# VectorE's taps of gate and value in turns, sums of a turn apart from its products, and samples' rows in the norm's buffers

**Profile.** One profiled execution on the slowest core, in us unless ns is written; L12 is line 12 of the kernel. 1 busy time (PEld: TensorE's weight loads), 2 busy tenths in 40 slices (PEclk: granted clock), 3 DMA queues, 4 the chain that ended last, 5 costly groups with the idle time before them and its releaser, 6 DMA issues.

```text
span 3669.0 us, 58113 instructions; the slowest of 8 cores (3646.5 to 3669.0 us)
## 1 busy us (share of the span) xinstructions
PE 3040.4 (83%) x18451; PEld 1399.1 (38%) x18776; DVE 2271.4 (62%) x3829; ACT 2210.2 (60%) x4879; POOL 622.4 (17%) x1158
## 2 busy tenths in 40 slices
PE   4586887988888898989897798987889778897896
PEld 2233433434334343433343344433434334343343
DVE  2373572756729476675847478493874838648393
ACT  2473653746547475666666376664856649566483
POOL 1120211212112121212121021210212112021120
PEclk9798998999999999999998899998999999999898
DMA  9997997979989798969978588786878868798684
GB/s 169 159 168 131 163 166 138 163 136 165 170 139 163 137 165 146 159 117 177 157 125 170 101 132 154 124 136 114 132 131 138 136 115 126 122 142 136 113 144 98
DMA packets 225737, 520.72 MB, mean 142 GB/s; under 512 B 28960, under 2 KB 70560, under 8 KB 225312
## 3 DMA queue, kind: packets, MB, share of 16 engines
q0 software_dynamic: 166944, 447.91, 76.7%
q1 hardware_dynamic: 58496, 69.08, 7.2%
HBM read 943.58 MB, written 25.48 MB: 264 GB/s over the span
## 4 chain that ended last, share of the span: by engine, by line
PE 38%; DMA 21%; DVE 15%; ACT 13%; issue 11%; SPq 2%; DVEq 0%; ACTq 0%; POOL 0%; POOLq 0%
PE psum L436 33%; ACT arena L658 11%; DVE arena L1332 7%; DMA gated_rows<-arena 6%; DMA arena<-w_down 4%; DMA arena<-gated_rows 4%; DVE arena L1340 3%; DMA arena<-w_ada 2%; PE psum L444 2%; PE psum L547 2%; ACT L658 2%; DMA arena<-w_in_ga 2%; DMA arena<-w_up 2%; DVE arena L1016 2%; DMA arena<-xp 1%
## 5 line engine op out<-in xcount | busy, mean ns | idle before, releaser
L436 PE MATMUL psum<-arena 128*128 128x512 bf16 (+1 forms) x14385 | 2790.7, 349 | 358.4 <-ACT arena L658 195.9
L436 PEld LDWEIGHTS psum<-arena 128*128 128x128 bf16 x14680 | 1252.7, 100 | 1849.9 <-issue 582.5
L1332 DVE SCALAR_TENSOR_TENSOR arena<-arena 128x512 f32<-128x512 bf16 x1760 | 1081.7, 654 | 227.0 <-ACT arena L658 156.9
L658 ACT ACTIVATE arena<-psum 128x512 bf16<-128x512 f32 (+5 forms) x1792 | 832.0, 539 | 528.4 <-PE psum L436 356.2
L658 ACT ACTIVATE arena<-arena 128x512 f32<-128x512 f32 (+8 forms) x1753 | 838.9, 557 | 445.9 <-DVE arena L1332 170.1
L658 ACT ACTIVATE arena<-psum,arena 128x512 f32<-128x512 f32 (+2 forms) x1236 | 812.0, 690 | 458.0 <-PE psum L436 240.3
L1463 POOL DMA_DIRECT2D arena<-w_up x704 | 379.2, 540 | 1178.0 <-PE psum L436 895.0
L1016 DVE TENSOR_TENSOR arena<-arena 128x1024 f32<-128x1024 f32 x128 | 156.1, 1220 | 451.2 <-ACT arena L658 451.2
L1340 DVE TENSOR_TENSOR arena<-arena 128x512 bf16<-128x512 f32 (+1 forms) x352 | 245.4, 701 | 27.2 <-ACT arena L658 27.2
L984 DVE TENSOR_TENSOR arena<-arena 128x1024 f32<-128x1024 f32 x128 | 154.9, 1222 | 142.2 <-ACT arena L658 142.2
L547 PE MATMUL psum<-arena 128*32 128x512 bf16 (+1 forms) x1920 | 123.8, 420 | 121.8 <-DMA arena<-gated_rows 90.4
(11 more groups left out here) (69 smaller groups left out, 536.5 us busy)
## 6 DMA issues: line engine op xcount, KB each, us to landing
arena<-w_up POOLq DMA_DIRECT2D x704, 256.0 KB, 6.9
arena<-w_down POOLq DMA_DIRECT2D x128, 704.0 KB, 13.5
arena<-w_ada POOLq DMA_DIRECT2D x64, 768.0 KB, 14.4
arena<-w_out POOLq DMA_DIRECT2D x128, 256.0 KB, 5.0
arena<-gated_rows SPq DMA_DIRECT2D x144, 135.0 KB, 9.7
arena<-cconv_cw POOLq DMA_DIRECT2D x16, 768.0 KB, 10.1
arena<-w_in_gb POOLq DMA_DIRECT2D x16, 768.0 KB, 8.8
arena<-w_in_ga POOLq DMA_DIRECT2D x16, 768.0 KB, 10.4
```

The lines of the kernel that those rows point to most:

```text
L436: ins = nc.tensor.matmul(out[:, 0:ncols(seg)], lhsT=lhs(k), rhs=rhs(k), start=(k == 0), stop=(k == nk - 1))
L658: return nc.scalar.activation(out=out, in_=in_, func=func, **kw)
L1332: v.scalar_tensor_tensor(out=dst, in0=U[:, gv, kk:kk + NPC] if seg == "p" else Us[:, gv, :, kk:kk + 4], scalar=wk, in1=dst, op0=ALU.mult, ...
```

**Timings so far.**

- time, median of 3 runs: 3667.8 us (lowest 3665.2)
- profiled execution, own time: 3670.05 us
- its span, slowest core (all cores): 3669.0 us (3646.5 to 3669.0)
- mean granted TensorE clock, by core: 0.944 to 0.948
- TensorE matmul busy: 3040.4 us, 83%
- VectorE busy: 2271.4 us, 62%
- ScalarE busy: 2210.2 us, 60%
- taps of the up-projection on VectorE (L1332): 1081.7 us in 1760 instructions
- TensorE waits for ScalarE ahead of its large matmuls (L436): 195.9 us, 134 times
- TensorE waits for the prompt's rows ahead of the convolution (L547): 90.4 us, 16 times
- TensorE waits for the samples' rows there: 28.3 us, 5 times
- DMA mean over the span: 142 GB/s
- chain that ended last: PE 38%, DMA 21%, DVE 15%, ACT 13%, issue 11%

**Computes.**

```python
h = rms_norm(x, g_mix_pre) * (1 + sc1) + sh1
proj = h @ w_in
u_pool, h_b, bg, cg, a_c, b_c = jnp.split(proj, list(o), axis=-1)
y_a, new_pool = pool_mixer(u_pool, past_pool, pos0, pool_w, pool_scale)
z_b = cg * h_b
conv_b, new_sconv = causal_dwconv(z_b, past_sconv, sconv_w)     # 3 taps
y_b = bg * conv_b
glu = a_c * jax.nn.sigmoid(b_c)
conv_c, new_cconv = causal_dwconv(glu, past_cconv, cconv_w)     # 31 taps
y_c = jax.nn.silu(layer_norm(conv_c + cconv_b, cln_g, cln_b))
mix = jnp.concatenate([y_a, y_b, y_c], axis=-1) @ w_out
x = x + gt1 * rms_norm(mix, g_mix_post)

h = rms_norm(x, g_ffn_pre) * (1 + sc2) + sh2
up = h @ w_up
up_c, new_ffn = causal_dwconv(up, past_ffn, ffn_conv_w)         # 3 taps
gate, val = jnp.split(up_c, 2, axis=-1)
ff = (jax.nn.silu(gate) * val) @ w_down
x = x + gt2 * rms_norm(ff, g_ffn_post)
```

**Patch.** In the up-projection VectorE makes tap 1 of gate and of value and then tap 0 of both, where it made both taps of the gate and then both of the value. `post_two` is split: of a pair of chunks the product comes ahead of `product(j - 1)` and the sum behind it; outside the up-projection the product of a pair comes ahead of the sum of the pair before. For the units with samples, ScalarE makes the first tap of a mixer chunk right behind that chunk's copy; `RPS[0]` moves from `H[0]`'s place to that of the norm's temporaries `TN`, so that SyncE issues the samples' first copies after the mixer's operand is made, and waits for the projection only ahead of the second; the layer norm's temporary moves from `TN[2]` to `TN[3]`.

```diff
-    RPS = [at(hm_lo + i * 2 * 16 * (HC + 4), 2 * 16 * (HC + 4), BF16).rearrange("p (g n) -> p g n", g=4) for i in range(2)]
+    RPS = [at(lo, 2 * 16 * (HC + 4), BF16).rearrange("p (g n) -> p g n", g=4) for lo in (tn_lo, hm_lo)]
...
                 gate("hb", 3 + c, c, AF.Copy)
-                if c:
+                if last:
+                    first_tap(c)
+                elif c:
                     first_tap(c - 1)
-            first_tap(2)
+            if not last:
+                first_tap(2)
...
-        def post_two(u, sub, k, src):
+        def post_scaled(u, sub, k, src):
...
             dve_done.made[("rs_read", n, "p")] = dve_done.value
+
+        def post_summed(u, sub, k, src):
...
             dve.wait_ge(dve_done, ("t", n, k))
...
+        def post_all(u, sub, src):
+            post_scaled(u, sub, 0, src)
+            for k in range(2, KC, 2):
+                post_scaled(u, sub, k, src)
+                post_summed(u, sub, k - 2, src)
+            post_summed(u, sub, KC - 2, src)
...
             else:
                 gated(0)
                 gated(1)
-                convolved(0)
+                tap(0, 1)
+                tap(1, 1)
+                tap(0, 2)
+                tap(1, 2)
+                times_gate(0)
                 gated(2)
-                convolved(1)
-                convolved(2)
+                times_gate(1)
+                tap(2, 1)
+                tap(2, 2)
+                times_gate(2)
...
-                s1, s2, t = ring.of[("ln1", l, q, seg)][:, 0:n], ring.of[("ln2", l, q, seg)][:, 0:n], TN[2][:, 0:n]
+                s1, s2, t = ring.of[("ln1", l, q, seg)][:, 0:n], ring.of[("ln2", l, q, seg)][:, 0:n], TN[3][:, 0:n]
...
             def taps_of(j):
                 U, Us = UPB[j % NUPB]
-                for gv in range(2):
-                    i, ci = 2 * j + gv, j + gv * NPAIR
-                    acc = ACC[j % NACC][:, gv]
-                    for kk in (1, 0):
+
+                for kk in (1, 0):
+                    for gv in range(2):
+                        i, ci = 2 * j + gv, j + gv * NPAIR
+                        acc = ACC[j % NACC][:, gv]
                         wk = pcol(l, "ffn_conv_w", kk * NFC + ci)
...
                 taps_of(j)
+                if P and 1 < j <= 5:
...
+                    post_scaled(P, 1, 2 * (j - 2), FF)
                 if j:
                     product(j - 1)
                 if P and 1 < j <= 5:
-                    if j == 2:
-
-                        dve.wait_ge(act_done, ("h", l, q, 1, KC - 1))
-                        if "s" in segs:
-                            dve.wait_ge(dve_done, ("hs", l, q, 1))
-                    post_two(P, 1, 2 * (j - 2), FF)
+                    post_summed(P, 1, 2 * (j - 2), FF)
...
         def turn(t, M):
 
             segs = segs_of(M[1])
-            for k in range(0, KC, 2):
-                post_two(M, 0, k, MX)
+            post_all(M, 0, MX)
...
-                sp.wait_ge(pe_done, ("bg", l, q, 2, "s"))
+                sp.wait_ge(act_done, ("h", l, q, 0, KC - 1))
+                sp.wait_ge(dve_done, ("hs", l, q, 0))
                 for c in range(3):
+                    if c == 1:
+                        sp.wait_ge(pe_done, ("bg", l, q, 2, "s"))
                     if c == 2:
                         sp.wait_ge(pe_done, ("cv", l, q, 0, "s"))
```

More of the change, by code:

```diff
@@ L1013, in post_two @@
             dve.wait_ge(act_done, ("y", n, k + 1, "p"))
-            to = src if sub and l == DEPTH - 1 else X[s]
             v.tensor_tensor(out=TN2[k // 2 % 2], in0=src["full"][:, k:k + 2, 0:NPC],
@@ L1018, in post_two @@
             dve_done.made[("rs_read", n, "p")] = dve_done.value
+        def post_summed(u, sub, k, src):
+            l, q = u
+            n, s = (l, q, f"post{sub}"), q % 2
             dve.wait_ge(dve_done, ("t", n, k))
+            to = src if sub and l == DEPTH - 1 else X[s]
             v.tensor_tensor(out=to["full"][:, k:k + 2, 0:NPC], in0=X[s]["full"][:, k:k + 2, 0:NPC], in1=TN2[k // 2 % 2], op=ALU.add
@@ L1226, in gated, with tap, times_gate @@
                                   in_=Zs[:, :, HS + 2:HS + 4].rearrange("p b j -> p j b")).then_inc(dve_done.inc(("tail_s", l, c)), 1)
-            def convolved(c):
+            def tap(c, kk):
                 Z, Zs = ZB[c % 2]
[L1231 to L1240, removed]
+                for seg in segs:
+                    if kk == 1:
+                        dve.wait_ge(act_done, ("ca0", l, q, c, seg))
+                    else:
+                        dve.wait_ge(dve_done, ("ca", l, q, c, seg, 1))
+                    dst = CA[c % 2][:, 0:NPC] if seg == "p" else by4(CA[c % 2][:, NPC:NCOL])
+                    v.scalar_tensor_tensor(out=dst, in0=Z[:, kk:kk + NPC] if seg == "p" else Zs[:, :, kk:kk + 4],
+                                           scalar=pcol(l, "sconv_w", kk * 3 + c), in1=dst, op0=ALU.mult, op1=ALU.add
+                                           ).then_inc(dve_done.inc(("ca", l, q, c, seg, kk)), 1)
+            def times_gate(c):
                 for seg in segs:
@@ L1253, in mix_in @@
                     gated(c)
-                    convolved(c)
+                    tap(c, 1)
+                    tap(c, 2)
+                    times_gate(c)
             else:
@@ L1344, in up_proj @@
                 taps_of(j)
-                if j:
-                    product(j - 1)
                 if P and 1 < j <= 5:
@@ L1352, in up_proj @@
                             dve.wait_ge(dve_done, ("hs", l, q, 1))
-                    post_two(P, 1, 2 * (j - 2), FF)
+                    post_scaled(P, 1, 2 * (j - 2), FF)
+                if j:
+                    product(j - 1)
+                if P and 1 < j <= 5:
+                    post_summed(P, 1, 2 * (j - 2), FF)
                 if P and j == 6:
@@ L1393, in beside @@
             if F and not M:
-                for k in range(0, KC, 2):
-                    post_two(F, 1, k, FF)
+                post_all(F, 1, FF)
                 post_samples(F, 1, FF)
```

**Effect.** Faster: a run takes 1.5% less time than it did.

The changed kernel took 3615.95 us (median of 4 runs, 3606.4 the lowest) where the kernel before took 3670.62 us on the same chip: a ratio of 0.9847, 95% interval 0.9812 to 0.9883, some 56 us or 1.5%. Run again on another chip it gave 0.9840 (0.9803 to 0.9877). Executions in which the cores of one die had a lower granted clock are left out of all ratios, and of such a profiled execution only the other die's cores are read.

A forecast was written before the change was run, and what follows sets the result against it. Up-projection: VectorE and TensorE almost level, TensorE taking over in plain turns, VectorE in front in post-norm turns. 3668 - 55 (up-projections) - 20 (samples) + 10 (DMA) gives about 3603 us, range 3555 to 3650 us.

The forecast's parts named there:

- The cost of a dependence: In the up-projection on VectorE, a dependent instruction starts 0.18 us later; plain turns fall by 0.36 us, post-norm turns by 0.54.
- That TensorE takes over: In the up-projection's plain turns TensorE, needing about 3.4 us, becomes the limit, so only some 0.2 of 0.36 us is kept.
- the 3.4 us of the prediction: Time TensorE needs for the sixteen matmuls of an up-projection turn, by the busy time of the profile's second stretch.
- The sum of an up-projection, about 4 us: Gains of plain, post-norm (2.2 us over four) and pre-norm turns together make about 4 us a unit.
- That 15 up-projections gain alike: 15 up-projections with both sides busy gain about 4 us each, 50 to 60 us in all.
- the 55 of the sum: Gain in us entered in the forecast for 15 up-projections, put at 50 to 60 us.
- The samples' part, 20 us: In four units with samples, TensorE's 2.11 us bank wait goes, about half of 6.53 us stays: some 5 us each.
- 10 us taken off for the DMA: Quicker up-projections ask for their weights sooner, with the DMA at a share of 1.02 to 1.05; this costs 10 us.
- The rival, a later silu that stalls TensorE each turn (3710 us): In the up-projection, the silu comes 0.7 us later, TensorE waits for banks: about 3710 us; slower by over 2% has 0.04.

**Why the prediction was right in its total and wrong in several of its terms.**

The forecast was 3603 us, between 3555 and 3650; 3615.95 us was measured. The main cause is that on VectorE no tap of the up-projection follows the tap whose result it needs: the sixteen up-projections lost 62 us together. The samples' part (first taps and first copies earlier) took off 20 us more, and 28 us were given back in other mixers. With the order of the up-projection's taps changed alone the kernel took 0.9945 (0.9913 to 0.9977) of its time before, with the samples' part alone 0.9935 (0.9901 to 0.9968), with all 0.9847. The mechanism was right; that the total came out so near is luck in part, as errors in the sum covered each other.

- **The cost of a dependence: right.** I read from the trace that an instruction which reads its forerunner's result starts 0.18 us late, and expected a plain turn of 3.28 us for 3.64 and a post-norm turn 0.54 us shorter. Measured were 3.26 and 5.52 for 6.10 us.
- **That TensorE takes over, so that only 0.2 of the 0.36 us of a plain turn is kept: wrong.** In seven up-projections most was kept: they fell from 97.8-102.8 to 90.2-95.1 us, by 7.0 to 7.9 us where 22 turns without any such loss would give 8.6. TensorE does need longer than a plain turn of VectorE: its unbroken stretches take 3.5 us for sixteen matmuls (180 in 39.87 us before, 48 in 10.52 us after; the 3.4 us of the prediction isn't what its row gives, 52.88 us for 256 matmuls, which is 3.3). But in turns with the post- or pre-norm VectorE needs 5.5 and 4.4 us, and TensorE runs ahead of it until it is out of free banks (in the fifth unit it then stands 1.34 us in a post-norm turn and 1.77 us in a pre-norm turn); the plain turns at 3.26 us then use up that lead. Over an up-projection TensorE needs 22 times 3.5, some 77 us by that estimate, and VectorE is still the slower one at over 90. I compared the engines turn by turn where the lead carries over. What TensorE and ScalarE take is small: VectorE waits 4.7 us for ScalarE in such an up-projection where it waited 2.8.
- **The sum of an up-projection, about 4 us: wrong by its own terms.** Fourteen plain turns at 0.2, four post-norm turns at 0.54 and four pre-norm turns at 0.36 make 6.4 us, and 96 us over fifteen up-projections, not 50 to 60.
- **That 15 up-projections gain alike: wrong, and it covered the misses above.** Those with samples gained nothing, because a samples' tap already parted the dependent ones: a plain turn there takes 4.10 us before and after. Those of the second and fourth unit were held by weights: with three quarters of the modulation weights left out they fell by 6.5 and 7.1 us, where they had fallen by 1.0 and 2.7. Seven up-projections at about 7.5 us and 9 us in the others came to 62 us, near the 55 of the sum. That is luck.
- **The samples' part, 20 us: right in its sum.** In the first of these mixers the wait of 2.11 us for a bank went, and that of 6.53 us for the rows became 4.54, where about half was to stay; the four mixers lost 20 us together.
- **10 us taken off for the DMA: mis-sized, and set in the wrong place.** I expected the quicker up-projection to be held up over its weights. Instead the mixers beside the first seven units (from the end of the up-projection to the next layer norm) grew by 28 us together, and TensorE stands there for the convolution's rows. Counted from the layer norm ahead of the fifth unit, VectorE finished the up-projection 7.6 us sooner and the first rows were written 7.7 us sooner, but the last of their three writes to DRAM took 15.9 us to land for 8.6 (means over the cores), so the last read back was issued only 3.9 us sooner and TensorE resumed only 2.7 us sooner. With a quarter of the weights loaded and the mixer's taps in their old order this growth is 3 us, and the kernel gains 96 us over the kernel before with a quarter of the weights. The Trainium skill, page "DMA: Bandwidth & Descriptors", section "Issuing engines are not separate DMA queues", says that transfers issued by different engines end up on the same 16 DMA engines and interleave. The traces agree: the rows, issued by SyncE, land in 3.7 us in the median when GpSimd loads a quarter of the weights, and in 9.8 and 14.4 us with all of them.
- **Not in the sum at all: the mixer's own taps in turns.** They make the product of chunk 0 wait for chunk 1's first tap, and TensorE up to 4.2 us for a bank, twelve times and 35.0 us in the trace. With whole weights that costs nothing that can be told, since the rows aren't there yet: with the mixer's taps back in their old order that wait all but goes, the wait for rows rises from 51.8 to 91.9 us in its place, and the ratio is 0.9870 (0.9820 to 0.9920) beside 0.9840 (0.9803 to 0.9877). With a quarter of the weights the new order costs 53 us. Had I followed who makes that first tap, and when, it was there to be read in the diff.
- **The rival, a later silu that stalls TensorE each turn (3710 us): did not come.** TensorE's waits for ScalarE ahead of its large matmuls went from 195.9 to 181.8 us.

Which transfer the rows' write meets, and so what of the 28 us is due to it, wasn't tried. Nor was the split of the post-norm by itself: with the up-projection's taps alone in turns the seven up-projections fell by 6.1 to 7.1 us, so that the other 0.7 to 1.1 us in each is put down to the split by subtraction.

**What to carry to other kernels.**

Where two chains of dependent instructions run on VectorE, lay them in turns; a samples' or second stream's instruction between two dependent ones does as well. But check for each instruction that moves forward what it waits for and what stands behind it: here the same trick gained 0.39 us a turn in one loop and held a PSUM bank for 4 us in another. And ask of every gained microsecond which transfer it must pull along: here, with the DMA engines at a share of 1.05, rows that were issued 7.7 us sooner released TensorE 2.7 us sooner.

**What the hardware showed beyond expectation.**

- A dependence between neighbours on VectorE costs about the same at two sizes: 1.32 for 1.14 us with 1024 elements a partition; four taps of 512 elements, two of them dependent, 3.04 for 2.65 us, 0.19 or 0.20 each. The duration of the dependent instruction in the profile doesn't show it (1.22 us both ways in the first case); only the distance between starts does.
- The rows' transfers of 135 KB between DRAM and the core took 3.7 us in the median to land with a quarter of the weights loaded, and 9.8 or 14.4 us with all of them. The same write of one mixer went from 4.3 to 14.2 us with all of them in the changed kernel, where it was issued 9 us sooner after the start of its unit's layer norm.
- Chips differ: the lowest time of the kernel before was 3665.2, 3669.92 and 3670.03 us on three and 3691.58 on a fourth, the one of the first four runs. There the mixers beside units 0 to 6 took 23 us more even with the samples' part alone, which moves only the layer norm's temporary in them; such a difference between traces of two chips was not read as an effect of a kernel.
